# Prompt attention: weights transposed piece by piece two pieces behind the scores, and one copy for both heads' banks

### Which function is being tuned?

```python
def _sb_block(q, k, v, q_pos, k_pos, bias):
    z = jnp.einsum('bqhd,bkhd->bhqk', q.astype(jnp.float32), k.astype(jnp.float32)) * (SB_HEAD_DIM ** -0.5)
    z = z + bias.astype(jnp.float32)[None, :, None, None]
    vis = k_pos[None, :] < q_pos[:, None]
    log_keep = jnp.where(vis, jax.nn.log_sigmoid(-z), 0.0)
    after = lax.cumsum(log_keep, axis=3, reverse=True) - log_keep
    a = jnp.where(vis, jnp.exp(jax.nn.log_sigmoid(z) + after), 0.0)
    return jnp.einsum('bhqk,bkhd->bqhd', a, v.astype(jnp.float32))

def _prompt_layer(h, w_in, conv_w, a_log, dt_bias, gdn_norm_g, sb_bias, w_out, ln_g, ln_b):
    c, zg, a, b, q, k, v, zs = _project(h, w_in)
    ...
    q = q.reshape(B, L, SB_HEADS, SB_HEAD_DIM)
    k = k.reshape(B, L, SB_HEADS, SB_HEAD_DIM)
    v = v.reshape(B, L, SB_HEADS, SB_HEAD_DIM)
    ...
    n_blk = (L - m) // SB_BLOCK
    qb = jnp.moveaxis(q[:, m:].reshape(B, n_blk, SB_BLOCK, SB_HEADS, SB_HEAD_DIM), 1, 0)
    pb = pos[m:].reshape(n_blk, SB_BLOCK)
    ob = lax.map(lambda t: _sb_block(t[0], k, v, t[1], pos, sb_bias), (qb, pb))
    ...
    y = _merge(h, o_gdn, zg, o_sb, zs, gdn_norm_g, w_out, ln_g, ln_b)
    return y, k.astype(h.dtype), v.astype(h.dtype), s2, conv_buf.astype(h.dtype)
```

### What was edited?

Pieces are cut at the borders of the 128-column blocks, so that each piece has whole blocks (3 or 4; 17 blocks in five pieces, 9 in three), and the transposes follow the pieces, not groups of their own. The order on TensorE is, for each n: the scores of piece n, the transposes of piece n - 2, the values of piece n - 3. The weights of a piece lie in a small tile of their own (a ring of four pairs, and four more for the pieces that hold the meta tokens). One copy takes both heads' banks of transposed weights: VectorE for even pieces, ScalarE for odd ones. The output bank alternates between two. VectorE scans piece n in turn n (before: one piece later) and does no products any more; GpSimd does them all. The casts of the identity and the mask are made in the DeltaNet stage. The scan's zero operand is a column of SBUF in place of one of PSUM.

```diff
@@ -1494,6 +1494,7 @@
 
         self.q_high = [p.sb(f"f_q_high{b}", [P, 2, OWN_TOK], F16, stack=st) for b in range(2)]
         self.q_low = [p.sb(f"f_q_low{b}", [P, OWN_TOK], F16, stack=st) for b in range(2)]
+        self.ident16, self.mask16 = (p.sb("f_" + n, [P, P], BF16, stack=st) for n in ("ident16", "mask16"))
 
...
@@ -1794,6 +1795,8 @@
                 if late is not None:
                     join(late)
 
+            dve.tensor_copy(ahead.ident16[:, :], p.ident).then_inc(s["cast"], 1)
+            dve.tensor_copy(ahead.mask16[:, :], p.con[:, C_NM:C_NM + P]).then_inc(s["cast"], 1)
             for hh in range(PARTS):
...
 LAG = 2
-RING = 6
 KEEPS = 4
-
-VECTOR_EACH = 3
-
-COPY_EACH = 3
+RING = 4
+
 Z_SCALE = SD ** -0.5 / (QK_SCALE * QK_SCALE)
 
 GATHER_FROM = 16
@@ -1913,33 +1913,29 @@
 
 def row_pieces(t):
 
-    w = N_META + P * t
-    n = -(-w // 512)
-    cut = [min(w, P * -(-(w * i // n) // P)) for i in range(n)] + [w]
-    return [(a, b) for a, b in zip(cut, cut[1:])][::-1]
+
+    n = -(-(t + 1) // 4)
+    sizes = [(t + 1) // n + (i < (t + 1) % n) for i in range(n)]
+    ends = [t + 1 - sum(sizes[:i]) for i in range(n + 1)]
+    return [(b, a) for a, b in zip(ends, ends[1:])]
...
-    W, L = TOK, N_META + SEQ
+    L = N_META + SEQ
     steps = [(hp, r) for hp in range(PAIRS) for r in ORDER]
-    pieces = [row_pieces(r + 1) for _, r in steps]
-    first_piece = np.cumsum([0] + [len(x) for x in pieces]).tolist()
-    groups = [(s, g) for s, (_, r) in enumerate(steps) for g in range(-(-(r + 2) // 4))]
-    first_group = np.cumsum([0] + [-(-(r + 2) // 4) for _, r in steps]).tolist()
-
-    def blocks(j):
-        s, g = groups[j]
-        return min(4, steps[s][1] + 2 - 4 * g)
-
+
+    pieces = [(s, i, b0, b1) for s, (_, r) in enumerate(steps) for i, (b0, b1) in enumerate(row_pieces(r + 1))]
+    N = len(pieces)
+    first_piece = [n for n, piece in enumerate(pieces) if piece[1] == 0] + [N]
     v_loaded, k_loaded = ahead.v_loaded, ahead.k_loaded
-    z_acc, z_read, kept, scanned = p.sem("z_acc"), p.sem("z_read"), p.sem("kept"), p.sem("scanned")
-    weighed, weighed_dve = p.sem("weighed_by_gpsimd"), p.sem("weighed_by_vector")
-    turned, at_out, av_done = p.sem("A_turned"), [p.sem("AT_first_head"), p.sem("AT_second_head")], p.sem("av_done")
-    o_copied, filled, cast = p.sem("po_copied"), p.sem("pa_filled"), p.sem("pa_cast")
+    z_acc, z_read, kept, scanned, weighed = p.sem("z_acc"), p.sem("z_read"), p.sem("kept"), p.sem("scanned"), p.sem("weighed")
+    turned, at_out, av_done = p.sem("A_turned"), p.sem("AT_out"), p.sem("av_done")
+    o_copied, filled = p.sem("po_copied"), p.sem("pa_filled")
     nil_set = p.sem("pa_nil_set")
...
-        a = [sb(f"a{i}", P, W) for i in range(RING)]
-        at = [sb(f"at{i}", P, 512) for i in range(4)]
-        ident16, mask16 = sb("ident16", P, P, dt=BF16), sb("mask16", P, P, dt=BF16)
+        a = [sb(f"a{i}", P, HALF) for i in range(2 * RING)]
+
+        a_meta = [sb(f"a_meta{i}", P, HALF) for i in range(4)]
+        at = [sb(f"at{i}", P, 2, HALF) for i in range(2)]
+        nil = sb("nil", P, 1)
         block = p.block(st)
         p.stage_sems += [*v_loaded, *k_loaded]
-        Z_BANK, T_BANK, O_BANK, NIL_BANK = 0, 4, 6, 7
+        Z_BANK, T_BANK, O_BANK = 0, 4, 6
         HEADS = (slice(0, SD), slice(SD, P))
 
-        def by_vector(n, e):
-
-            return e == 1 and 0 <= n < first_piece[-1] - 1 and n % VECTOR_EACH == 0
-
-        def all_weighed(eng, n):
-
-            shared = len([m for m in range(n) if by_vector(m, 1)])
-            eng.wait_ge(weighed, START + 2 * n - shared)
-            after(eng, weighed_dve, shared)
-
-        def weights(s, e, i):
-
-            off = L - pieces[s][0][1]
-            c0, c1 = pieces[s][i]
-            return (a[(2 * s + e) % RING][:, M0 + off + c0:M0 + off + c1], keep[(2 * s + e) % KEEPS][:, off + c0 + 1:off + c1 + 1])
-
-        def seconds(s, i):
-
-            n = len(pieces[s]) if s < len(steps) else 1
-            if s < LAG:
-                return range(0)
-            lo, hi = first_group[s - LAG], first_group[s - LAG + 1]
-            return range(lo + (hi - lo) * i // n, lo + (hi - lo) * (i + 1) // n)
-
-        def over_steps(piece, second):
-            for s in range(len(steps) + LAG):
-                for i in range(len(pieces[s]) if s < len(steps) else 1):
-                    piece(s, i)
-                    for j in seconds(s, i):
-                        second(j)
+        def columns(n):
+
+            _, _, b0, b1 = pieces[n]
+            return max(0, P * b0 - M0), P * b1 - M0
+
+        def width(n):
+            return columns(n)[1] - columns(n)[0]
+
+        def last_key(s):
+            return columns(first_piece[s])[1]
+
+        def z_of(n, e):
+            return ps[:, Z_BANK + 2 * (n % 2) + e, 0:width(n)]
+
+        def with_meta(n):
+            return pieces[n][2] == 0
+
+        def weights_tile(n, e):
+
+            if with_meta(n):
+                return a_meta[2 * (pieces[n][0] % 2) + e]
+            return a[2 * ((n - pieces[n][0]) % RING) + e]
+
+        def weights_of(n, e):
+            lo = M0 if with_meta(n) else 0
+            return weights_tile(n, e)[:, lo:lo + width(n)]
+
+        def shared_with(n):
+
+            if with_meta(n):
+                before = [m for m in range(n) if with_meta(m) and (pieces[n][0] - pieces[m][0]) % 2 == 0]
+            else:
+                before = [m for m in range(n) if not with_meta(m) and (n - pieces[n][0] - m + pieces[m][0]) % RING == 0]
+            return before[-1] if before else None
+
+        def keep_at(n, e):
+
+            s, (lo, hi) = pieces[n][0], columns(n)
+            off = L - last_key(s)
+            return keep[(2 * s + e) % KEEPS], off + lo, off + hi
+
+        def output_of(s, half=slice(0, P)):
+            return ps[half, O_BANK + s % 2, 0:P]
 
...
         @block.tensor
         def _(pe):
-            def scores(s, i):
-                if s >= len(steps):
-                    return
+            def scores(n):
+                s, i, _, _ = pieces[n]
                 hp, r = steps[s]
-                n = first_piece[s] + i
-                lo, hi = pieces[s][i]
+                lo, hi = columns(n)
                 if s % len(ORDER) == 0 and i == 0:
                     pe.wait_ge(k_loaded[hp % 2], START + ahead.KEYS * (hp // 2 + 1))
                 at = OWN_AT.index(r + 1) * P
                 if n >= 2:
                     pe.wait_ge(z_read, START + n - 1)
+                for e in range(2):
+                    pe.matmul(z_of(n, e), ahead.q_high[hp % 2][:, e, at:at + P], k[hp % 2][:, e, lo:hi], start=True, stop=False)
                 for e, half in enumerate(HEADS):
-
-                    z = ps[:, Z_BANK + 2 * (n % 2) + e, 0:hi - lo]
-                    pe.matmul(z, ahead.q_high[hp % 2][:, e, at:at + P], k[hp % 2][:, e, lo:hi], start=True, stop=False)
-                    m = pe.matmul(z, ahead.q_low[hp % 2][half, at:at + P], k[hp % 2][half, e, lo:hi], start=False, stop=i > 0)
+                    m = pe.matmul(z_of(n, e), ahead.q_low[hp % 2][half, at:at + P], k[hp % 2][half, e, lo:hi], start=False, stop=i > 0)
                 if i == 0:
                     for e in range(2):
-                        m = pe.matmul(ps[:, Z_BANK + 2 * (n % 2) + e, hi - lo - P:hi - lo], ident16[:, :], mask16[:, :], start=False, stop=True)
+                        m = pe.matmul(z_of(n, e)[:, width(n) - P:width(n)], ahead.ident16[:, :], ahead.mask16[:, :], start=False, stop=True)
                 m.then_inc(z_acc, 1)
 
-            def turn(j):
-                s, g = groups[j]
-                r = steps[s][1]
-                if g == 0:
-                    all_weighed(pe, first_piece[s + 1])
-                c = W - P * (r + 2)
+            def turn(n):
+                _, _, b0, b1 = pieces[n]
                 for e in range(2):
-                    if j:
-                        pe.wait_ge(at_out[e], START + j)
-                    for n in range(blocks(j)):
-                        b = 4 * g + n
-                        m = pe.transpose(ps[:, T_BANK + e, n * P:(n + 1) * P], a[(2 * s + e) % RING][:, c + b * P:c + (b + 1) * P], p.ident)
+                    pe.wait_ge(weighed, START + 2 * n + e + 1)
+                    if n and e == 0:
+                        pe.wait_ge(at_out, START + n)
+                    for b in range(b1 - b0):
+                        m = pe.transpose(ps[:, T_BANK + e, b * P:(b + 1) * P], weights_tile(n, e)[:, b * P:(b + 1) * P], p.ident)
                     m.then_inc(turned, 1)
 
-            def values(j):
-                s, g = groups[j]
+            def values(n):
+                s, i, b0, b1 = pieces[n]
                 hp, r = steps[s]
-                if g == 0 and s % len(ORDER) == 0:
-                    pe.wait_ge(v_loaded[hp % 2], START + 16 * (hp // 2 + 1))
-                for e in range(2):
-                    pe.wait_ge(at_out[e], START + j + 1)
-                if g == 0 and s:
```

(208 more changed lines are left out.)

### Where does the old version spend its time?

One profiled execution on the slowest core, in us unless ns is written; L12 is line 12 of the kernel. 1 busy time (PEld: TensorE's weight loads), 2 busy tenths in 40 slices (PEclk: granted clock), 3 DMA queues, 4 the chain that ended last, 5 costly groups with the idle time before them and its releaser, 6 DMA issues. The chain is left out here.

```text
span 870.9 us, 14715 instructions; the slowest of 8 cores (858.2 to 870.9 us)
## 1 busy us (share of the span) xinstructions
PE 767.1 (88%) x5763; PEld 502.9 (58%) x5763; DVE 520.4 (60%) x940; ACT 349.9 (40%) x730; POOL 328.8 (38%) x301
## 2 busy tenths in 40 slices
PE   1989999899899999998998948879996899987895
PEld 1767797355555555555545437768885266664452
DVE  5666573255676783865597424445554889863434
ACT  4534442425435271444242203423332867734210
POOL 1225434112534516443141604443321547745411
PEclk9999999899999999998999988989999599998998
DMA  7455331325437353354412836463310636417300
GB/s 218 143 151 167 109 108 61 92 37 92 152 70 163 75 68 157 63 156 94 123 59 77 181 125 175 112 164 100 108 50 16 177 86 158 149 50 245 96 26 26
DMA packets 97331, 97.47 MB, mean 112 GB/s; under 512 B 37197, under 2 KB 81089, under 8 KB 96238
## 3 DMA queue, kind: packets, MB, share of 16 engines
q1 hardware_dynamic: 94702, 88.14, 37.9%
q0 software_dynamic: 2560, 8.39, 3.3%
HBM read 69.99 MB, written 26.52 MB: 111 GB/s over the span
## 5 line engine op out<-in xcount | busy, mean ns | idle before, releaser
L912 PE MATMUL ps<-hT_hi,c_w_hi 128*128 128x512 f16 (+1 forms) x480 | 164.1, 351 | 5.2 <-DVE c_w_lo L1143 4.3
L912 PE MATMUL ps<-hT_lo,c_w_hi 128*128 128x512 f16 (+1 forms) x480 | 163.9, 350 | 0.0
L912 PE MATMUL ps<-hT_hi,c_w_lo 128*128 128x512 f16 (+1 forms) x480 | 163.2, 350 | 0.0
L1417 POOL TENSOR_TENSOR c_w_lo<-w_raw,c_w_hi 128x1024 f16<-128x1024 f32 x23 | 64.2, 2791 | 137.1 <-ACT w_raw L993 137.1
L494 PE MATMUL ps<-wt_hi,hT_hi 128*128 128x264 f16 (+2 forms) x296 | 85.6, 289 | 7.9 <-DVE wt_lo L424 2.9
L494 PE MATMUL ps<-wt_hi,hT_lo 128*128 128x264 f16 (+2 forms) x296 | 85.5, 289 | 0.0
L494 PE MATMUL ps<-wt_lo,hT_hi 128*128 128x264 f16 (+2 forms) x296 | 85.5, 289 | 0.0
L912 PEld LDWEIGHTS ps<-hT_hi,c_w_hi 128*128 128x128 f16 x480 | 47.5, 99 | 49.7 <-DVE c_w_lo L1143 4.4
L912 PEld LDWEIGHTS ps<-hT_hi,c_w_lo 128*128 128x128 f16 x480 | 47.3, 99 | 46.4 <-issue 1.9
L912 PEld LDWEIGHTS ps<-hT_lo,c_w_hi 128*128 128x128 f16 x480 | 47.3, 98 | 43.7 <-issue 1.5
L545 ACT ACTIVATE h<-ps,lnT 128x128 f32<-128x128 f32 x136 | 49.2, 468 | 50.3 <-PE ps L487 50.1
(11 more groups left out here) (409 smaller groups left out, 1672.2 us busy)
## 6 DMA issues: line engine op xcount, KB each, us to landing
w_raw<-w_blocks SPq DMA_DIRECT2D x24, 512.0 KB, 4.1
xin<-x SPq DMA_DIRECT2D x17, 512.0 KB, 4.8
d_ld<-chan SPq DMA_DIRECT2D x17, 512.0 KB, 4.8
v_rows<-vb SPq DMA_DIRECT2D x17, 256.0 KB, 2.5
chan<-c_y_v SPq DMA_DIRECT2D x4, 1088.0 KB
chan<-c_y_k SPq DMA_DIRECT2D x4, 1088.0 KB
k_split<-c_y_k SPq DMA_DIRECT2D x4, 1032.0 KB, 4.9
d_dense<-mats SPq DMA_DIRECT2D x17, 192.0 KB, 2.8
```

The lines of the kernel that those rows point to most:

```text
L912: m = pe.matmul(ps[:, ci if full else OWN_BANK, 0:width], pairs[n % 3][a][:, c, :], src[b][:, c, c0:c0 + width], start=(c == 0 and k == 0) ...
L1417: pool.tensor_tensor(pairs[n % 3][1][:, :, :], raw[n % 2][:, :, :], pairs[n % 3][0][:, :, :], ALU.subtract).then_inc(w_low, 1)
```

### What were the times without the change?

| | before |
|---|---|
| measured, median of 3 runs | 888.32 us (873.56 to 903.9) |
| the profiled execution's own time | 872.69 us |
| its span on the slowest core (core 7) | 870.9 us |
| spans of the eight cores | 858.2 to 870.9 us |
| mean granted TensorE clock, by core | 0.946 to 0.953 |
| TensorE matmul busy | 767.1 us (88%), 5763 instructions |
| VectorE busy | 520.4 us (60%), 940 |
| ScalarE busy | 349.9 us (40%), 730 |
| GpSimd busy | 328.8 us (38%), 301 |

### Faster or slower?

The kernel now needs 2.9% more time.

With the change the kernel took 901.9 us (median of 4 runs, 895.74 to 913.36); the kernel before took 882.25 us over its 4 runs (873.56 to 903.9). Two of the four runs before and one of the four after were disturbed ones, so the ratio is taken from the others, 873.56 and 876.18 us (mean 874.9) against 899.89, 903.92 and 895.74 us (mean 899.9): it is 1.0286, with a 95% interval of 1.0169 to 1.0402. The kernel is slower, by about 3%; whether by more than 2% the interval leaves open. The profiled execution took 899.89 us.

The account below looks back on a forecast made before the run. TensorE and VectorE both bound mid-stage, about 3.1 us per piece. Terms -1.7 - 8 + 9 + 7 - 4 = +2.3 us, less half of 5 us for the clock: about 0; from profiled 872.7, 875 us taken, range 862 to 893.

Parts of the forecast that it names:

- the one on mid-stage: Attention mid-stage: 3.5 us from scores to next transposes against 3.0 us of TensorE work; 7 us more, 4 returned.
- VectorE's copy behind two scans: Mid-stage: VectorE scans the newest piece (1.9 us) before its 0.95 us copy; half a us every second piece, 7 us more.
- VectorE's lighter load: Mid-stage: without 11 products and with fewer copies, VectorE falls from 2.9 to about 2.4 us per piece, returning 4 us.
- The head: Attention's start at half clock: TensorE also transposes and multiplies, about 4.5 us a piece against 2.4; 9 us more.
- The clock: Attention stage: an earlier return of TensorE's clock would give 5 us, of which half was taken off.
- The drain: End of the attention: three pieces left to finish in place of eight, about 8 us less.
- The casts: Before the attention: casting ahead of the stage, where the mask's cast held TensorE's first score, gains 1.7 us.
- GpSimd: Attention mid-stage: GpSimd's work per piece rises to about 1.85 us.
- The other way that the prediction named: Attention: single pair of transposed banks, copy behind two scans, 0.6 us more every piece, 19 us, 894 us; slower-by-over-2% chance 0.04.

### Why was the prediction wrong?

The prediction was 875 us, no change, with a range of 862 to 893 us. In the runs compared the kernel took 899.9 us in the mean against 874.9 before, a ratio of 1.0286 (1.0169 to 1.0402). The main cause is that the transposes now wait for a chain through VectorE and GpSimd: on the slowest core TensorE was idle for 30.9 us ahead of its transposes, against 5.5 us before (30.6 and 3.7 us in the mean of the cores), and the attention took 123.9 us in the mean of the cores, against 107.1. The step of the prediction that failed is the one on mid-stage: it priced the wait for VectorE's copy at 3 us net, from scans as long as before, and it was 8 to 12 us. Two things made that chain long. The traces show both; their shares are open, as no run separates them.

- **The zero operand of the scan, which the prediction passed over.** The change moved it from PSUM to SBUF, so that a scan has both its inputs in SBUF, and GpSimd's products do too. The prediction took 1.9 us for two scans, from the kernel before. In the trace after, a scan of 384 columns takes 958 ns where GpSimd is idle, but 1265 ns in the mean and up to 3075 ns where it is at work; before, with the zero in PSUM, it took 991 ns beside a busy GpSimd and never over 1015. All 64 scans went from 60.3 to 75.8 us on the slowest cores, and GpSimd's products from 931 ns to 1077 ns in the mean of all (those of 512 columns beside a scan took 1697 ns, alone 1095). The kernel before had a sign of it: of VectorE's own products, which read SBUF twice, the one of 400 columns beside an idle GpSimd took 549 ns and the one beside a busy GpSimd 916 ns. Laid out from the trace, the stage would be about 12 us shorter without the hold-up; that is an estimate. The Trainium skill, SBUF — State Buffer, section Who interferes with whom, says that "A DVE instruction with two SBUF inputs contends with a GpSimd instruction that reads SBUF". It also says that one with at most one SBUF input does not, outside the modes in which VectorE uses two ports. This case agrees on both sides, by the 3075 ns after and the 1015 ns before.
- **VectorE's copy behind two scans.** The prediction named this, at half a us on every second piece, 7 us in all, of which VectorE's lighter load would return 4. The direction was right and the size was not. From the ninth piece to the last, a piece took 3.15 us before and 3.68 us after on core 1, which is 12 us over 23 pieces; on core 7 3.21 and 3.56, which is 8 us. The net 3 us became 8 to 12 (11 in the mean of the cores), with the hold-up of the scans in it. Nothing was returned: VectorE, busy for 28.4 of 30 us before, was busy for 24.3 of 30, and idle for 26.1 us ahead of its scans, waiting for gates whose scores stood behind the waiting transposes. A lighter VectorE gave back nothing, as the work went round in a chain. Laid out from the trace, the stage would be about 10 us shorter with the copies ahead of the scans (an estimate).
- **The head.** The forecast was 9 us more, since TensorE at half clock now also transposes there, at about 4.5 us a piece for four or five pieces. The first eight pieces took 16.9 us before and 29.5 us after in the mean of the cores: 12.6 us more, at 3.7 us for each of the eight. That is the pace of the pieces behind them too (3.65 us), which are mostly at full clock, so it was hardly the clock that set it. On core 1 the first six scans (four of 512 columns, two of 384) took 9.67 us together, the last four of them beside GpSimd's products of 1.5 to 2.0 us each.
- **The clock.** The forecast took off 2.5 us for an earlier return. The clock did come back sooner, 17 to 18 us into the stage where it had taken 26. But TensorE now waits in mid-stage, and there the clock fell again, for 10 to 20 us on each core, where before it never did: 33.3 us at 1.2 GHz in all, against 26.2. The prediction had no term for this. What it cost is not separated from the waits.
- **The drain.** The forecast was 8 us less. From the start of the last scores to the end of the stage it went from 16.6 to 11.3 us on core 1, from 18.4 to 9.0 us on core 7, and by 6.9 us in the mean of the cores. This step held, a little too large.
- **The casts.** The forecast was 1.7 us less. Counted from GpSimd's first instruction of the stage, TensorE's first score now comes after 0.04 us in place of 1.85, and VectorE's first scan after 3.3 us in place of 4.7, as it still waits for a page table of another job. So 1.4 to 1.8 us were gained, ahead of the stretch that is called the attention here. The first score stands at 667.7 to 680.5 us, and in this scatter of the stages ahead the gain isn't to be seen.
- **GpSimd.** The forecast was 1.85 us for each piece, at the length of a product before. Its products took 57.3 + 11.6 = 68.9 us on core 1, 2.15 us a piece, and 16 gathers stand between them. Before, the transposes ran two whole steps behind and waited for copies alone. Now four gathers near the end delay a product, and TensorE waits 4.94 us for it. The prediction had no term for the distance.
- **Behind the attention** the rest of the kernel took 88.0 us in the mean against 85.2, all of it on cores 0 to 3. On the slowest core it took 92.1 us, against 82.8 us for the same core before, and the granted clock over it was 0.88, against 0.93. The change has no instruction there. Whether TensorE's idle stretches at the end of the attention bring the lower clock is open.

In the mean of the cores the attention thus took 12.6 + 11.1 - 6.9 = 16.8 us more, where the forecast for this stretch (9 + 7 - 4 - 8 - 2.5) was 1.5 us. That alone would have led from the profiled 872.7 us to 889.5. The rest of the difference between the two slowest cores lies outside it: 5.9 us in a first score that came later, and 5.0 us behind the attention, for neither of which the record shows a cause.

The other way that the prediction named, the single pair of banks costing 0.6 us more on every piece and ending at 894 us, was the nearest to what happened: the pieces from the ninth on cost 0.48 us more each in the mean of the cores. But it rested on the copy alone, with scans as long as before. All outcomes slower by over 2% were given a chance of 0.04.

### What carries over to other kernels?

A constant operand is not free to lie anywhere: where a broadcast zero fills the second input of a VectorE instruction, see in the diff which memory it comes from, and whether GpSimd is busy at the time; here that turned scans of 1.0 us into scans of up to 3.1 us. When a software pipeline is shortened, price the distance it gives up: list what each engine does between a result and its use (a copy behind two scans, four gathers in a row) and compare the sum with the new distance, not busy times with the stage. And a full engine made lighter brings nothing unless the waits ahead of it fall too: here VectorE's idle time ahead of its scans rose from 1.4 to 26.1 us.

### What did the hardware show that was not expected?

- A scan with both inputs in SBUF and a GpSimd instruction wait for each other, at times for the whole of the other's run, and don't always share evenly: on core 1 scans of 512 columns in the head took 2.05 and 2.04 us beside products of 1.82 to 2.00 us, and 1.23 us with GpSimd idle. One scan of 384 columns took 3.07 us, over the end of a gather and two products of 512 columns, which took 1.10 and 1.09 us, as long as alone.
- Gathers issued by GpSimd are held up as well: 963 ns in the mean in this stage where no scan runs and 1374 ns, at most 1909, where one does. With the zero in PSUM they took 1002 ns beside a scan.
- The granted clock fell inside the attention, not just at its start: 0.72 from 776 to 788 us on core 1, over TensorE's idle stretch of 4.94 us, and 0.74 from 716 to 728 us, where before it was 1.00 in mid-stage throughout.
